# Float32 products for seven instead of sixteen units of a feed-forward stage, and one buffer for its inner rows

### What is the reference?

```python
D_MODEL, D_FF, CONV_W = 1024, 2816, 3
up = rmsnorm(x, g_ffn) @ w_up
a, b = up[..., :D_FF], up[..., D_FF:]
a_ext = jnp.concatenate([conv_hist.astype(a.dtype), a], axis=1)
conv = conv_b + sum(a_ext[:, j:j + T] * conv_w[j] for j in range(CONV_W))
x = x + (jax.nn.silu(conv) * b) @ w_down
```

### What does the change do?

`DIRECT` goes from sixteen units to seven: up units 2 and 5 of chunks 0 and 1 and up unit 5 of chunks 2, 3 and 4. Up unit 2 of chunks 2, 3 and 4, up unit 1 of chunk 5, and down units 2, 6, 10, 14 and 18 are split. `hidden`, which the direct down units read, has one buffer instead of three, and its first columns are no longer cleared.

```diff
-DIRECT = frozenset([UNIT[f"up{c}", i] for c in range(NC) for i in ((2, 5) if CHUNKS[c][1] == 4 else (1,))] +
-                   [UNIT["down", CHUNKS[c][0] + 2] for c in range(NC - 1)])
+DIRECT = frozenset([UNIT[f"up{c}", i] for c in range(NC - 1) for i in ((2, 5) if c < 2 else (5,))])
...
-        hidden = place("hidden", [P, 3, 4, M])
+        hidden = place("hidden", [P, 4, M])
...
-                    products(UNIT["down", f], [(ps[0:M, 6 + i, :], HALVES[i], P, hid_hi[:, f, :], hid_lo[:, f, :], True, f == 0, False) for i in range(2)],
-                             whole=[hidden[:, f // 4 % 3, f % 4, :]] * 2)
+                    products(UNIT["down", f], [(ps[0:M, 6 + i, :], HALVES[i], P, hid_hi[:, f, :], hid_lo[:, f, :], True, f == 0, False) for i in range(2)])
...
-                copy(hid_hi[:, f0:f0 + nf, BACK:M], hidden[:, c % 3, 0:nf, BACK:M]).then_inc(hid_hi_ready, 1)
+                copy(hid_hi[:, f0:f0 + nf, BACK:M], hidden[:, 0:nf, BACK:M]).then_inc(hid_hi_ready, 1)
...
-                if c == 0:
-                    nc.vector.memset(hidden[:, :, :, 0:BACK], 0.0)
...
-                nc.vector.tensor_tensor(hidden[:, c % 3, 0:nf, BACK:M], silu[:, 0:nf, BACK:M],
+                nc.vector.tensor_tensor(hidden[:, 0:nf, BACK:M], silu[:, 0:nf, BACK:M],
...
-                minus(hid_lo[:, f0:f0 + nf, BACK:M], hidden[:, c % 3, 0:nf, BACK:M], hid_hi[:, f0:f0 + nf, BACK:M]).then_inc(hid_lo_ready, 1)
+                minus(hid_lo[:, f0:f0 + nf, BACK:M], hidden[:, 0:nf, BACK:M], hid_hi[:, f0:f0 + nf, BACK:M]).then_inc(hid_lo_ready, 1)
```

### What does the profiler show before the change?

How to read it: one execution, slowest core, us unless ns; L and a number is a source line. 1 busy time by engine, 2 the same in 40 slices (tenths; PEclk the granted TensorE clock), 3 DMA queues, 4 the chain that set the end, 5 groups by cost and what they waited for, 6 DMA issues and landing times.

```text
span 342.9 us, 5631 instructions; the slowest of 8 cores (337.3 to 342.9 us)
## 1 busy us (share of the span) xinstructions
PE 316.2 (92%) x1712; PEld 225.8 (66%) x1712; DVE 244.9 (71%) x355; ACT 209.2 (61%) x318; POOL 35.0 (10%) x66
## 2 busy tenths in 40 slices
PE   5998999968799899999989999999999999999880
PEld 3776797965487787988756686765555555566440
DVE  0659599739996467741598945997997859668971
ACT  3680791485465557642688856778859546583543
POOL 2030000403652011220000000000000000000000
PEclk9899999996989989999999999999999999999996
DMA  6999331032984728333599999799999999999401
GB/s 143 317 350 314 105 121 65 2 122 80 264 270 128 217 88 242 128 124 127 178 300 328 336 352 335 270 279 302 362 334 343 312 317 337 331 342 331 183 1 36
DMA packets 22205, 78.16 MB, mean 228 GB/s; under 512 B 2828, under 2 KB 2844, under 8 KB 21920
## 3 DMA queue, kind: packets, MB, share of 16 engines
q1 hardware_dynamic: 20896, 72.94, 65.9%
q0 software_dynamic: 1280, 4.86, 4.4%
HBM read 75.83 MB, written 1.96 MB: 227 GB/s over the span
## 4 chain that ended last, share of the span: by engine, by line
PE 51%; DMA 15%; DVE 11%; ACT 10%; issue 8%; SPq 2%; DVEq 0%; ACTq 0%; POOL 0%; POOLq 0%
PE ps L617 30%; DMA w_raw<-stream 7%; PE ps L618 7%; PE ps L611 5%; DVE w_lo L1408 5%; DMA mem_raw<-mem_by_feature 4%; ACT w_hi L1099 3%; DMA x_raw<-x_by_feature 3%; PE ps L636 2%; PE ps L637 2%; PE ps L638 2%; DVE conv L1708 1%; ACT mem_hi L1099 1%; DVE cum_s L1491 1%; DVE k_f L1459 1%
## 5 line engine op out<-in xcount | busy, mean ns | idle before, releaser
L1408 DVE TENSOR_TENSOR w_lo<-w_raw,w_hi 128x1024 fp32r<-128x1024 f32 x118 | 140.0, 1221 | 28.9 <-ACT w_hi L1099 27.8
L1099 ACT ACTIVATE w_hi<-w_raw 128x1024 fp32r<-128x1024 f32 (+1 forms) x119 | 119.9, 1044 | 28.8 <-DMA w_raw<-stream 26.9
L617 PE MATMUL ps<-w_hi,xt_hi 128*76 128x512 f32 (+1 forms) x88 | 37.1, 427 | 0.0
L617 PE MATMUL ps<-w_hi,xt_lo 128*76 128x512 f32 (+1 forms) x88 | 32.8, 377 | 0.0
L617 PE MATMUL ps<-w_lo,xt_hi 128*76 128x512 f32 (+1 forms) x88 | 25.6, 377 | 0.0
L611 PE MATMUL ps<-w_raw,xt 128*76 128x512 f32 (+1 forms) x48 | 20.7, 556 | 0.0
L618 PE MATMUL ps<-mem_hi,w_hi 128*128 128x256 f32 x64 | 18.3, 315 | 0.0
L618 PE MATMUL ps<-mem_lo,w_hi 128*128 128x256 f32 x64 | 18.1, 311 | 0.0
L617 PEld LDWEIGHTS ps<-w_hi,xt_lo 128*76 128x76 f32 x88 | 12.7, 145 | 8.1 <-issue 2.8
L618 PE MATMUL ps<-x_hi,w_hi 128*128 128x288 f32 x64 | 17.5, 300 | 0.6 <-DVE v_lo L1411 0.6
L617 PEld LDWEIGHTS ps<-w_hi,xt_hi 128*76 128x76 f32 x88 | 12.7, 145 | 8.0 <-issue 2.8
(11 more groups left out here) (342 smaller groups left out, 671.5 us busy)
## 6 DMA issues: line engine op xcount, KB each, us to landing
w_raw<-stream SPq DMA_DIRECT2D x133, 512.0 KB, 14.6
x_raw<-x_by_feature SPq DMA_DIRECT2D x8, 288.0 KB, 9.1
cst<-constants POOLq DMA_DIRECT2D x1, 1448.0 KB, 11.1
mem_raw<-mem_by_feature POOLq DMA_DIRECT2D x1, 1024.0 KB, 15.1
conv_a<-a_tok POOLq DMA_DIRECT2D x5, 152.0 KB, 6.8
w_raw<-stream SPq DMA_DIRECT2D x2, 256.0 KB, 5.0
x_own_sb<-x_own POOLq DMA_DIRECT2D x1, 304.0 KB, 15.4
g_fin<-g_final POOLq DMA_DIRECT2D x1, 304.0 KB, 9.3
```

Of the source, the lines that this page charges most:

```text
L617: return mm(out, x, w, start=start, stop=stop, skip_group_check=shared) if moves else (mm(out, w, x, start=start, stop=stop, skip_group_ch ...
L1099: return nc.scalar.activation(out, x, ACT.Copy, scale=scale)
L1408: return nc.vector.tensor_tensor(out, x, f32(hi), ALU.subtract)
```

### What were the times without the change?

| what | value |
|---|---|
| time, median of 2 runs | 357.95 us (357.8 to 358.09) |
| profiled execution, its own time | 344.44 us |
| its span on the slowest core | 342.9 us |
| busy, share of the span | PE 92%, PEld 66%, DVE 71%, ACT 61%, POOL 10% |
| HBM read | 75.83 MB, 227 GB/s over the span with the writes |
| 240 to 250 us: busy of 10 us | PE 10.00, DVE 10.00, ACT 8.45; DMA 361 GB/s |
| 260 to 270 us | PE 10.00, DVE 9.55, ACT 7.10; DMA 344 GB/s |
| 290 to 300 us | PE 10.00, DVE 6.75, ACT 5.88; DMA 334 GB/s |
| 310 to 320 us | PE 8.80, DVE 8.39, ACT 5.28; DMA 328 GB/s |
| 320 to 330 us | PE 10.00, DVE 8.63, ACT 4.15; DMA 66 GB/s |

### What was expected?

The prediction took TensorE as nearly gapless in the feed-forward stage, with the chain leaving it for VectorE in the last 35 us; 2.4 + 1.2 - 0.7 = 2.9 us of loss gave 361 us, range 355 to 367.

### Faster or slower?

Change in run time: +1.6%.

| | before | after |
|---|---|---|
| time, median | 344.62 us (10 runs) | 348.7 us (11 runs, 348.01 to 351.04) |
| ratio after to before, 95% interval | | 1.016 (1.0123 to 1.0196) |
| profiled execution, its span | 344.44 us, 342.9 us | 348.37 us, 346.8 us |

The kernel is 1.6% slower, about 5.5 us. Four of the ten executions before, the two behind the 357.95 us known ahead of the result among them, took 356.4 to 358.1 us and the other six 342.8 to 344.7 us; the ratio leaves those four out, the median does not, so the two medians differ by only 4.1 us.

A forecast was written before the change was run, and what follows sets the result against it.

The forecast's parts named there:

- The base: Whole kernel: the stated time before, 357.95 us, to which the forecast added its expected loss to reach 361 us.
- its sum: Last 35 us: 2.4 us plus 1.2 us less 0.7 us, a net loss of 2.9 us.
- TensorE gains nine times 0.33 us, and most of it does not reach the end: Feed-forward stage: nine split products save TensorE 3.0 us, most of it expected not to reach the end.
- Two subtractions delay down unit 12 by up to 2.4 us: Last 35 us: subtractions of last chunk's up unit 1 and down unit 10 precede unit 12's low part, 2 x 1.22 us.
- unit 18 adds 1.2 us less 0.7 us for the two shorter products: After chunk 5's convolution: down unit 18 newly needs its low part, 1.2 us more, less 2 x 0.33 us on TensorE.
- The 0.7 us: Behind down unit 12's low part: TensorE's saving from two shorter products, 2 x 0.33 us.
- already the later one behind chunk 5's convolution: End of the stage: VectorE already later there, so unit 18's low part adds its 1.2 us.
- ScalarE would hold back the gate of every chunk, 368 us: Every chunk's gate: held behind ScalarE's copies, TensorE waits six times about 1.2 us; slower by over 2%, chance 0.17.
- One buffer costs nothing by itself: Inner rows: a single buffer is free, as only the direct down units read them late.

### Why was the prediction wrong?

The main cause first: in the last 30 us the kernel goes mainly at the pace of VectorE, and the change puts three more subtractions there. With only the last four of the nine units split (up unit 1 of chunk 5, down units 10, 14 and 18) the kernel was 1.43% slower (interval 1.08 to 1.78%), nearly the whole 1.6%; with only the other five split it was unchanged, ratio 1.0000. From the low part of chunk 3's inner rows to the second residual addition after the stage took 25.7 us before and 28.4 to 30.0 us after. This stretch followed VectorE's own time in it: with unit 18 alone split it was 26.4 us, with eight units split and unit 18 direct 27.0 us, and 31.4 us where four subtractions ran on GpSimd and VectorE stood 6.6 us beside them. That last kernel was to show the time come back with VectorE freed, but VectorE was not freed, so the cause is shown by the sums and not by taking it away.

- The base. The prediction added its sum to 357.95 us and came to 361 us, range 355 to 367; 348.7 us was measured against 344.62 us before. This step failed, and it alone put the time out of the range. The profiled execution on the same page said 344.44 us, 4% below the stated median of two. The two numbers could not both be the usual time, and the prediction used the one and read all its rows from the other. From 344.62 us its sum would have given 347.5 us, and a range of 12 us would have held the result although the sum was about half of the loss.
- TensorE gains nine times 0.33 us, and most of it does not reach the end. Right: a split unit took 1.38 us and a direct one 1.72 us after, too, and the gain came back as waiting. TensorE's waits from 225 to 338 us went from 0.2 to 1.8 us a core to 3.1 to 6.8 us. On the slowest core the largest, 3.4 us, is at the turn of chunk 4, whose values ScalarE copies out only behind copies of units that are still landing, with a DMA share of 1.00 from 295 to 305 us. With only the five earlier units split this wait was 4.8 us on the slowest core, at an unchanged time.
- Two subtractions delay down unit 12 by up to 2.4 us, and unit 18 adds 1.2 us less 0.7 us for the two shorter products. This sum, 2.9 us, was too small against 5.5 us. Of the two subtractions in front of unit 12 only that of down unit 10 counted in full, 1.13 us; that of up unit 1 falls ahead of chunk 3's convolution, where VectorE waits for ScalarE's copies anyway. The missing subtraction is that of down unit 14: it was counted only as a shorter product, though its low part stands in front of chunk 5's convolution, 1.14 us on VectorE. The 0.7 us never came: behind its shorter products TensorE stood for VectorE, 2.0 us for the low part of unit 18 on the slowest core. And VectorE was not already the later one behind chunk 5's convolution, as the prediction had it: before, it stood 1.02 us for TensorE at the end. So unit 18 split alone cost 0.16%, not distinguishable from nothing, and left VectorE a stand of 0.28 us.
- The terms as measured. Three subtractions, down units 10, 14 and 18, 3.4 us, less 0.7 us of that slack: 2.7 us, on every core. On two of the eight cores, the slowest among them, 1.6 us more for a lower TensorE clock after the wait for unit 18. And VectorE's wait for the gate of chunk 3 grew from 0.65 us to 1.8 us on the slowest core (2.0 us in the median), as two more copies, of up unit 1 of chunk 5 and of down unit 10, now stand in front of it on ScalarE. Together that is 5.4 us on the slowest core. From VectorE's last residual addition ahead of chunk 0 to the second one after the stage that core took 5.9 us more, 107.5 us instead of 101.6 us; the profiled execution as a whole was only 3.9 us longer, since it came to the stage 2.1 us sooner. On the mean of the eight cores the stage took 4.1 us more, 3.2 us of it in the last 30 us. The longer wait at the gate shows in the medians of all five kernels in which these two units are split and in no other, but it was not tried by itself.
- ScalarE would hold back the gate of every chunk, 368 us, was the strongest way to a larger loss. It was so at one gate out of six, chunk 3's, and for 1.2 us on the slowest core.
- One buffer costs nothing by itself: with three buffers put back the kernel was still 1.18% slower (0.93 to 1.44%). The step is not refuted; a cost of up to some 0.9% is not excluded.

### What carries over to other kernels?

Where engines prepare work for TensorE in a fixed order, look for the stretch in which the preparing engine has no idle time left in front of its instructions; there, in this kernel, each of three added subtractions counted with its 1.13 us, and TensorE's shorter products for nothing. Count all the added instructions in front of each step of that chain, and the slack at its end only once. And take the base for a prediction from the execution whose rows are used, above all when it and the stated time disagree by more than the effect in question.

### What was not expected of the hardware?

GpSimd's subtraction of two SBUF operands held VectorE up for most of the time it ran. With four 128x1024 subtractions moved to GpSimd, at 2.4 us each (3.25 us for the last) where VectorE takes 1.22 us, a VectorE subtraction of 128x296 that overlapped one took 2.81 us instead of 0.47 us, four `tensor_scalar` of 128x74 took 3.10 us together instead of 1.01 us, and five subtractions 7.97 us instead of 5.76 us; the kernel was 1.88% slower than before, no faster than with these subtractions on VectorE (1.60%). The Trainium skill, "SBUF — State Buffer", section "Who interferes with whom", says that a VectorE instruction with two SBUF inputs contends with a GpSimd instruction that reads SBUF, over a port pair that is an exclusive lock; the trace agrees, with 2.81 us against 0.47 us.

A wait of 2 us can cost the clock as well as itself, and need not. The granted clock of the slowest core after the change, in two stretches (us, PE, PEld, DVE, ACT and POOL busy, PEclk, DMA share, GB/s):

```profile
325.00:330.00 5.00, 3.55 (x16) 1.94 (x14) 3.64 (x12) 1.83 (x4) 0.00 (x0) 1.00 0.00 0
330.00:335.00 5.00, 4.49 (x13) 2.71 (x14) 3.77 (x4) 0.71 (x1) 0.00 (x0) 0.66 0.00 0
```

TensorE stood 1.97 us up to 330.51 us, for the low part of down unit 18, and the mean granted clock from 330 to 335 us was 0.66. Its next matmuls start 0.43 us apart:

```profile
331.32 0.63 PE L616 MATMUL ps<-w_hi,hid_hi 128*76 128x512 f32 x1
331.74 0.63 PE L616 MATMUL ps<-w_hi,hid_lo 128*76 128x512 f32 x1
...
334.19 0.39 PE L616 MATMUL ps<-w_hi,hid_lo 128*76 128x512 f32 x1
334.42 0.39 PE L616 MATMUL ps<-w_hi,hid_hi 128*76 128x512 f32 x1
```

That is the lower of the two levels, 1.2 GHz; at 334.19 us they are 0.23 us apart, the upper one, 2.4 GHz. Core 2 waited the same 2.0 us for the same unit and kept a granted clock of 1.00 from 330 to 335 us; from the low part of chunk 3's inner rows to the second residual addition it took 28.4 us, the slowest core 29.9 us. Why the one core kept its clock and the other did not is not shown.
